# A decoder layer whose first norm turns the raw rows by a diagonal of scales

**Trace summary.** How to read it: one execution, slowest core, us unless ns; L and a number is a source line. 1 busy time by engine, 2 the same in 40 slices (tenths; PEclk the granted TensorE clock), 3 DMA queues, 4 the chain that set the end, 5 groups by cost and what they waited for, 6 DMA issues and landing times.

```text
span 531.4 us, 7968 instructions
## 1 busy us (share of the span) xinstructions
PE 494.1 (93%) x3276; PEld 313.4 (59%) x3276; DVE 242.5 (46%) x393; ACT 176.6 (33%) x258; POOL 15.2 (3%) x29
## 2 busy tenths in 40 slices
PE   4999999969989999999988999999999898988993
PEld 2997998748757888888876534333333242423341
DVE  6757777556533529445647823151314040413143
ACT  2744555754690425355136210110111010200113
POOL 6500000000000000000000000000000000000000
PEclk9999999979985999999998899999999998999997
DMA  8994444440440066192969379999999999999921
GB/s 290 339 336 160 160 159 158 159 158 1 159 158 0 2 231 244 51 389 71 426 241 427 136 302 422 422 421 422 421 419 421 422 422 422 421 423 421 422 120 80
DMA packets 34236, 144.25 MB, mean 271 GB/s; under 512 B 2145, under 2 KB 4209, under 8 KB 21922
## 3 DMA queue, kind: packets, MB, share of 16 engines
q1 hardware_dynamic: 33666, 142.62, 68.0%
q0 software_dynamic: 544, 1.26, 0.8%
HBM read 142.83 MB, written 1.05 MB: 271 GB/s over the span
## 4 chain that ended last, share of the span: by engine, by line
PE 72%; DMA 13%; DVE 6%; ACT 5%; issue 2%; SPq 1%; DVEq 0%; ACTq 0%
PE bank L1368 26%; PE bank L1609 23%; DMA ring<-in_moe_w 13%; PE bank L1355 10%; PE bank L1620 2%; PE bank L1600 2%; DVE ring_lo L799 1%; PE bank L1491 1%; PE bank L1492 1%; DVE work L1280 1%; DMA work<-in_norm_mix_gain 1%; PE bank L1326 1%; PE bank L1466 1%; ACT diff L617 1%; PE bank L1678 1%
## 5 line engine op out<-in xcount | busy, mean ns | idle before, releaser
L1609 PE MATMUL bank<-ring,work 128*32 128x512 f32 x1536 | 171.9, 599 | 7.2 <-DMA ring<-in_moe_w 6.4
L1609 PEld LDWEIGHTS bank<-ring,work 128*32 128x32 f32 x1536 | 47.5, 110 | 116.5 <-issue 102.3
L799 DVE TENSOR_TENSOR ring_lo<-ring,w_hi 128x2048 fp32r<-128x2048 f32 x38 | 86.5, 2295 | 25.6 <-ACT w_hi L560 25.6
L560 ACT ACTIVATE w_hi<-ring 128x2048 fp32r<-128x2048 f32 x37 | 70.3, 1909 | 70.3 <-PE bank L1368 42.6
L1368 PE MATMUL bank<-w_hi,x_hi 128*128 128x512 f32 x144 | 39.4, 395 | 0.4 <-DVE work L850 0.4
L1280 DVE SCALAR_TENSOR_TENSOR work<-bank,st,work 128x512 f32<-128x512 f32 x8 | 9.0, 1126 | 65.0 <-PE bank L1609 65.0
L1368 PE MATMUL bank<-w_hi,x_lo 128*128 128x512 f32 x144 | 38.6, 390 | 0.0
L1368 PE MATMUL bank<-ring_lo,x_hi 128*128 128x512 f32 x144 | 38.5, 390 | 0.0
L1368 PEld LDWEIGHTS bank<-w_hi,x_hi 128*128 128x128 f32 x144 | 26.5, 188 | 6.8 <-issue 1.4
L1368 PEld LDWEIGHTS bank<-w_hi,x_lo 128*128 128x128 f32 x144 | 27.0, 188 | 5.7
L1368 PEld LDWEIGHTS bank<-ring_lo,x_hi 128*128 128x128 f32 x144 | 27.0, 188 | 5.7
(11 more groups left out here) (281 smaller groups left out, 597.2 us busy)
## 6 DMA issues: line engine op xcount, KB each, us to landing
ring<-in_moe_w SPq DMA_DIRECT2D x96, 1024.0 KB, 14.6
ring<-in_w_in SPq DMA_DIRECT2D x13, 2048.0 KB, 8.1
ring<-in_w_out SPq DMA_DIRECT2D x2, 2048.0 KB, 10.9
ring<-in_w_in SPq DMA_DIRECT2D x2, 1024.0 KB, 9.1
ring<-in_w_up_b SPq DMA_DIRECT2D x1, 2048.0 KB, 7.4
ring<-in_w_up_c SPq DMA_DIRECT2D x1, 2048.0 KB, 7.4
ring<-in_w_up_a SPq DMA_DIRECT2D x1, 2048.0 KB, 8.1
h_sb<-in_x SPq DMA_DIRECT2D x2, 512.0 KB, 4.0
```

Source lines behind the costliest of these rows:

```text
L560: act.activation(hi(q), raw(q), ACT.Copy).then_inc(w_hi_ready, 1)
L799: dve.tensor_tensor(lo(q), raw(q), hi(q).bitcast(F32), ALU.subtract).then_inc(w_lo_ready, 1)
L1609: ins = pe.matmul(bank[cols, dst, :], lhsT[:, k, first + j * STRIP:first + (j + 1) * STRIP], rhs[e][:, k, :], start=(k == 0), stop=(k == n ...
```

**Timings so far.**

- time, median of 3 runs: 532.65 us (532.55 to 533.38)
- the profiled execution's own time: 533.18 us
- its span in the profile: 531.4 us
- PE busy: 494.1 us (93%)
- DVE / ACT / POOL busy: 242.5 / 176.6 / 15.2 us
- DMA queues 1 / 0 (share of 16 engines): 68.0% / 0.8%
- granted TensorE clock, mean: 0.965

**Reference program.**

```python
def rms_norm(x, g):
    y = x * lax.rsqrt(jnp.mean(x * x, axis=-1, keepdims=True) + EPS)
    return y * g

xn = rms_norm(x, norm_mix_gain)            # (256, 1024)
proj = xn @ w_in                           # w_in: (1024, 7168)
# split into u_A v_A | q_B k_B v_B | q_C k_C v_C | gate logits; three mixing branches
# (spatial gating with gmlp_w_s, differential attention, stick-breaking attention),
# gated sum, @ w_out, residual; then norm, a top-2 mixture of 16 experts, residual, final norm
```

**Change tried.** The gain comes as eight rows of 128 and is turned into eight columns by one small transpose. Each tile's scales are put on a diagonal (ident times scale), and the raw rows are multiplied by that diagonal as the moving operand, which turns and scales them at once; each tile has its own chain from square sum to diagonal. The gain is applied where the turned blocks are copied (scale of the copy, scalar of the remainder), one block of 256 columns at a time. TensorE begins with five matmuls of constants into a bank not otherwise used then. The small loads are issued after chunk 1, and VectorE's set-up of constants and ScalarE's second table load come after the first splits.

```diff
@@ -209,7 +209,8 @@
         col_rows = late[:, 2 * T:6 * T].rearrange("p (i t) -> p i t", i=2)
         scratch = work[:, 4096:5120]
         gated_up = scratch.rearrange("p (a n) -> p a n", a=TT)
-        gain_row = work[0:1, 0:D]
+        gain_rows = work[0:KD, 0:P]
+        rs_diags = xn[:, :, 0:P]
 
         gain = sb("gain", [P, D])
         sub_gain = sb("sub_gain", [P, 1])
@@ -262,7 +263,8 @@
         ws_masked = sem("ws_masked")
         bias_scaled, bias_masked = sem("bias_scaled"), sem("bias_masked")
         act_stat, dve_stat = sem("act_stat"), sem("dve_stat")
-        gain_spread, xn_ready = sem("gain_spread"), sem("xn_ready")
+        head_mean, head_rs, head_diag = sem("head_mean"), sem("head_rs"), sem("head_diag")
+        gain_turned, gain_ready = sem("gain_turned"), sem("gain_ready")
         turned = sem("turned")
         turn_taken_a, turn_taken_d = sem("turn_taken_a"), sem("turn_taken_d")
         ws_turned, wsT_ready = sem("ws_turned"), sem("wsT_ready")
@@ -348,6 +350,7 @@
         SSB, MSB, RSB = 56, 64, 72
         SSV, MSV, RSV = 80, 82, 84
         COLS, SLOTS, SLOT0, GATES = 100, 104, 108, 110
+        MIX_GAIN = 116
 
         def col(c, n=1):
             return st[:, c:c + n]
@@ -403,7 +406,7 @@
         def _(sp):
             for a in range(TT):
                 sp.dma_start(h_sb[:, a, :], x[0, a * P:(a + 1) * P, :]).then_inc(ld_x[a], 16)
-            sp.dma_start(gain_row, norm_mix_gain).then_inc(ld_gain, 16)
+            sp.dma_start(gain_rows, norm_mix_gain.rearrange("a (k p) -> (a k) p", p=P)).then_inc(ld_gain, 16)
             def load(slots, matrix, idx, landed):
 
                 for b in range(2):
@@ -502,7 +505,7 @@
             def rows(ap):
                 return ap.partition_broadcast(P)
 
-            pool.wait_ge(first_half, 16)
+            pool.wait_ge(*full_at(1))
             pool.dma_start(ws, gmlp_w_s[0].rearrange("g t s -> t g s")).then_inc(ld_ws, 16)
             small = [(lam_in[:, :, :], rows(diff_lambda[0])), (v_gain[:, :], rows(gmlp_v_gain[0])),
                      (sub_gain[:, :], diff_subln_gain[0].rearrange("(p a) -> p a", a=1)),
@@ -538,18 +541,19 @@
                 act.activation(dst, src, ACT.Sqrt).then_inc(act_stat, 1)
 
             act.preload_act_table_set("sqrt_and_others")
-            for a in range(TT):
-                act.wait_ge(ld_x[a], 16)
-                if a:
-                    act.wait_ge(act_stat, a)
-                square_sum(h_sb[:, a, :], col(SS + a), D)
-            sqrt(col(RS, TT), col(MS, TT), 2)
-            for g in range(4):
-                act.wait_ge(turned, g + 1)
-                act.activation(x_hi[:, 2 * g:2 * g + 2, :], bank[:, SC + g, :].rearrange("p (k t) -> p k t", t=T),
-                               ACT.Copy).then_inc(turn_taken_a, 1)
-
-            act.preload_act_table_set("natural_log_exp_and_others")
+            act.wait_ge(ld_x[0], 16)
+            square_sum(h_sb[:, 0, :], col(SS), D)
+            act.wait_ge(head_mean, 2)
+            act.activation(col(RS), col(MS), ACT.Sqrt).then_inc(head_rs, 1)
+            act.wait_ge(ld_x[1], 16)
+            act.wait_ge(act_stat, 1)
+            square_sum(h_sb[:, 1, :], col(SS + 1), D)
+            sqrt(col(RS + 1), col(MS + 1), 2)
+            act.wait_ge(gain_ready, 1)
+            for k in range(KD):
+                act.wait_ge(turned, k // 2 * 2 + 2)
+                act.activation(x_hi[:, k, :], bank[:, SC + k // 2, k % 2 * T:(k % 2 + 1) * T], ACT.Copy,
+                               scale=col(MIX_GAIN + k)).then_inc(turn_taken_a, 1)
 
             def split_hi(q):
                 if q >= NU:
@@ -561,6 +565,7 @@
 
             for q in (1, 2):
                 split_hi(q)
+            act.preload_act_table_set("natural_log_exp_and_others")
 
             def proj(c, half):
                 split_hi(2 * c + half + 3)
@@ -804,6 +809,28 @@
             dve.wait_ge(consts_dve, 2)
             for h in range(BH):
                 dve.tensor_scalar(b_bias[:, h, :], dist, -SLOPES[h], None, ALU.mult).then_inc(bias_scaled, 1)
+            dve.wait_ge(act_stat, 1)
+            dve.tensor_scalar(col(MS), col(SS), 1.0 / D, EPS, ALU.mult, ALU.add).then_inc(head_mean, 1)
+            dve.wait_ge(head_mean, 1)
+            dve.reciprocal(col(MS), col(MS)).then_inc(head_mean, 1)
+            dve.wait_ge(ident_ready, 1)
+            dve.wait_ge(head_rs, 1)
+            dve.tensor_scalar(rs_diags[:, 0, :], ident[:, :], col(RS), None, ALU.mult).then_inc(head_diag, 1)
+            dve.wait_ge(gain_turned, 1)
+            dve.tensor_copy(col(MIX_GAIN, KD), bank[:, UP, 0:KD]).then_inc(gain_ready, 1)
+            dve.wait_ge(act_stat, 2)
+            mean_inverse(col(MS + 1), col(SS + 1), D)
+            dve.wait_ge(act_stat, 3)
+            dve.tensor_scalar(rs_diags[:, 1, :], ident[:, :], col(RS + 1), None, ALU.mult).then_inc(head_diag, 1)
+            dve.wait_ge(*unit_at(0))
+            dve.tensor_copy(hi(0), raw(0)).then_inc(w_hi_first, 1)
+            for k in range(KD):
+                dve.wait_ge(turn_taken_a, k // 2 * 2 + 2)
+                dve.scalar_tensor_tensor(out=x_lo[:, k, :], in0=bank[:, SC + k // 2, k % 2 * T:(k % 2 + 1) * T],
+                                         scalar=col(MIX_GAIN + k), in1=x_hi[:, k, :].bitcast(F32),
+                                         op0=ALU.mult, op1=ALU.subtract).then_inc(turn_taken_d, 1)
+            split_lo(0)
+            split_lo(1)
             dve.tensor_copy(col(SLOT0), dist[:, 0:1])
             dve.tensor_scalar(desc, iota[:, 0:E], -1.0, float(E), ALU.mult, ALU.add)
             dve.tensor_scalar(base_e[:, 0:FIRST], iota[:, 0:FIRST], float(J), -1.0, ALU.mult, ALU.add)
@@ -819,23 +846,6 @@
             dve.wait_ge(consts_dve, 3)
             for row, expert in ((XB, 1), (YA, 2), (YB, 3)):
                 dve.memset(plan_f[:, row, 0:1], float(expert))
-            dve.wait_ge(act_stat, 2)
-            mean_inverse(col(MS, TT), col(SS, TT), D)
-            dve.wait_ge(act_stat, 3)
-            dve.wait_ge(gain_spread, 2)
-            for a in range(TT):
-                dve.scalar_tensor_tensor(out=xn[:, a, :].rearrange("p (b n) -> p b n", b=2),
-                                         in0=h_sb[:, a, :].rearrange("p (b n) -> p b n", b=2), scalar=col(RS + a),
-                                         in1=bank[:, PJ:PJ + 2, :], op0=ALU.mult, op1=ALU.mult).then_inc(xn_ready, 1)
-            dve.wait_ge(*unit_at(0))
-            dve.tensor_copy(hi(0), raw(0)).then_inc(w_hi_first, 1)
-            for g in range(4):
-                dve.wait_ge(turn_taken_a, g + 1)
-                dve.tensor_tensor(x_lo[:, 2 * g:2 * g + 2, :],
-                                  bank[:, SC + g, :].rearrange("p (k t) -> p k t", t=T),
-                                  x_hi[:, 2 * g:2 * g + 2, :].bitcast(F32), ALU.subtract).then_inc(turn_taken_d, 1)
-            split_lo(0)
-            split_lo(1)
 
             def ws_turn(_):
                 dve.wait_ge(ws_turned, 1)
@@ -1321,23 +1331,25 @@
         @block.tensor
         def _(pe):
             pe.wait_ge(pool_step, 2)
+            pe.wait_ge(ident_ready, 1)
+
+            for i in range(5):
+                pe.matmul(bank[:, UP + 1, 0:T], ident[:, :], ones[:, :].unsqueeze(1).to_broadcast([P, 2, P]),
+                          start=True, stop=True)
             pe.wait_ge(ld_gain, 16)
-            for b in range(2):
-                pe.matmul(bank[:, PJ + b, :], ones[0:1, :], gain_row[:, b * CW:(b + 1) * CW], start=True, stop=True)\
-                  .then_inc(gain_spread, 1)
-            pe.wait_ge(ident_ready, 1)
+            pe.transpose(bank[:, UP, 0:KD], gain_rows, ident[0:KD, 0:KD]).then_inc(gain_turned, 1)
+
             for a in range(TT):
-                pe.wait_ge(xn_ready, a + 1)
+                pe.wait_ge(head_diag, a + 1)
                 for k in range(KD):
-                    ins = pe.transpose(bank[:, SC + k // 2, (k % 2) * T + a * P:(k % 2) * T + (a + 1) * P],
-                                       xn[:, a, k * P:(k + 1) * P], ident[:, :])
-                    if a and k % 2:
+                    ins = pe.matmul(bank[:, SC + k // 2, (k % 2) * T + a * P:(k % 2) * T + (a + 1) * P],
+                                    h_sb[:, a, k * P:(k + 1) * P], rs_diags[:, a, :], start=True, stop=True)
+                    if a:
                         ins.then_inc(turned, 1)
-            pe.wait_ge(turn_taken_a, 4)
 
             def ws_turn(_):
                 pe.wait_ge(ws_masked, 1)
-                pe.wait_ge(turn_taken_d, 4)
+                pe.wait_ge(turn_taken_d, KD)
                 for g in range(NG):
                     ins = pe.transpose(bank[:, TR, g * P:(g + 1) * P], ws[:, g, :], ident[:, :])
                 ins.then_inc(ws_turned, 1)
@@ -1346,12 +1358,12 @@
 
                 parts = ((hi(q), x_hi), (hi(q), x_lo), (lo(q), x_hi))
                 for part, (w, xp) in enumerate(parts):
-                    if q == 0 and part == 1:
```

(3 more changed lines are left out.)

**Forecast.** VectorE was taken as the front's next limit: the first projection's third part at 17.0 us against 21.50 gains 4.5 us, carried to the end less about 0.2 us, giving 528.3 us, range 526.9 to 530.0 us.

**Effect.** Run time went down by 0.92%.

The kernel after takes 528.03 us (median of 4 executions, 526.67 to 528.49) against 533.01 us in the runs beside it: ratio 0.9908, 95% interval 0.9882 to 0.9934. The prediction was 528.3 us. The profiled execution took 528.49 us, its span is 526.7 us.

The account below looks back on a forecast made before the run.

Parts of the forecast that it names:

- the spreading and the full-width multiplies: Gain row's two spreading matmuls and normalising multiplies, in the first 24 us; removing them lets x_hi and w_hi meet 4 us earlier.
- the third part of the first projection: TensorE's projection step behind the first weight remainder (2.46 us); forecast at 17.0 us against 21.50, a gain of 4.5 us.
- The eight remainders: VectorE's narrower remainders before the first weight remainder: estimated 3.0 us instead of 2.48, because each pays its own start.
- the turns of the raw rows by the diagonal: TensorE's real matmuls of 2048 columns before the projection: 7.5 us at the spreading matmuls' rate, ending near 13.7 us.
- a slow first projection: First two projection parts at the slow rate of their first sixteen matmuls: about 2 us of gain lost, called unlikely.
- the chain is TensorE's own work, or transfers released by it: Everything behind the first projection's third part: the shift should carry to the end, less about 0.2 us.
- the later small loads, if they matter, collide with weight chunks: Strongest way to slower: mask late for the spatial weights' turn, costing more than 4.3 us, ending near 534.0 us; slower 0.04.

**Why the prediction was right, and the step that was missing.**

Main cause of the measured gain: two halves of the change that, in these kernels, only work together. The new front (norm chain, diagonal, constants) lets TensorE reach its second chunk of projection some 4 to 5 us earlier, and the later small loads let chunk 1, the second 2 MB chunk of the weights, arrive 3 to 4 us earlier, so that it is there. With the small loads alone moved the kernel took 532.33 us (ratio 1.0002 to the kernel before); with all but that move 532.56 us (ratio 1.0007); with both 528.03 and, repeated, 528.45 us (0.9908 and 0.9922).

- That the spreading and the full-width multiplies come off the path, and VectorE's rounding, remainders and weight remainder become the limit. Right: the chain of the kernel after is the landing of the first weight half at 9.56 us, then 1.23, 3.14 and 2.21 us of VectorE, and the third part of the first projection, which needs that weight remainder, starts at 16.20 us instead of 21.50; 17.0 was forecast. The eight remainders took 3.22 us against an estimate of 3.0. Most of the 0.8 us between 17.0 and 16.20 is the landing, for which the forecast took 10.21 us. That is GpSimd's start behind the landing (0.28 us behind VectorE's in the two traces that show both), and the rest is chance: a second traced execution of the same kernel had the landing at 10.81 us and the third part at 17.45.
- That the turns of the raw rows by the diagonal, as real matmuls, take 7.5 us at the slow rate and end near 13.7 us, just ahead of the remainders. They took 3.84 us and ended at 10.72 us, since TensorE had its quick rate by then. Without the five constant matmuls that TensorE begins with they took 5.41 us and the kernel 529.57 us, so the constants give 1.1 to 1.5 us by the medians, not quite clear of noise, and most of the gain does not depend on them.
- That the constant matmuls make a slow first projection unlikely. The projection was quick: its second part took 2.08 us against 2.52 in the kernel before. But it took 2.08 us without the constants too, so they were not what made it so. What they can speed up is the turns, and not every time. In the first trace five constants took 4.20 us, the last of them quick, and the turns behind them 3.84 us. In a trace of the same front with early small loads they took 4.63 us, and the turns 5.92 us; in the second trace of the kernel after the five also took 4.63 us, but the turns were quick. The Trainium skill, TensorE: Matmul & The Clock Gate, section "What's actually happening", says that the point at which the quick rate comes shifts from run to run; these traces agree, 4.20 against 4.63 us for the same five matmuls from the same start, 1.72 us.
- That behind this the chain is TensorE's own work, or transfers released by it, so that the shift carries to the end. This is the step that failed, although the time came out: the shift was 5.30 us at the third part, 5.20 at the first attention scores and 4.7 us of the span. It carries only while chunk 1's transfer, issued near 3 us and released by nothing that TensorE does, arrives in time. The kernel before had 2.8 us to spare there: ScalarE's two roundings of chunk 1 began at 22.04 us, its copy out of the projection bank behind them, for which TensorE's second chunk waits, ended at 26.24, and that second chunk began only at 29.18. A front 5 us shorter uses that up. With the small loads left early, chunk 1 landed at 21.51 us, two roundings, a table load and a copy stood behind it on ScalarE, and TensorE could start only at 27.30 us, after 1.45 us of waiting.
- That the later small loads, if they matter, collide with weight chunks. They were counted as a risk, whose 534.0 us is worked out from no row, and not as a term of the gain. The gain needs their move: early, they held the queues at 206 GB/s in 18 to 20 us where the kernel after moves 390. That the total came out without this term is luck, as the change had the move in it. The risk itself did not come: the spatial weights were masked by 26.23 us, before their turn at 35.50.

The price of the missing step is read from the two kernels with early loads. Early loads alone cost 4.1 us against the repeated kernel after by the medians (532.56 against 528.45 us, on two chips) and 4.5 us by the ratios to the kernel before. With ScalarE's 1.28 us table load moved ahead as well, so that it no longer stood in that row, it was 2.4 us (530.86). The traces fit the 2.8 us that the kernel before had to spare: with early loads TensorE's second chunk began 1.9 us earlier than in the kernel before, with the table load also out of the row 2.7 us earlier, and with late loads 5.2 and 4.0 us earlier in the two traces.

What stays open: chunk 1's lateness accounts for 2.1 or 3.3 us of the 4.1 (TensorE's second chunk at 27.30 us against 25.23 and 23.98 in the two traces of the kernel after). The traced execution with early loads took 531.43 us, 1.1 below its own median, and the second trace of the kernel after 529.54 us, 1.1 above its own. The matmuls of the first gather behind the router vary by up to 1.4 us between traces; which of these makes up the rest of the medians was not seen. The later place of VectorE's set-up of constants was not tried alone.

**What to carry to other kernels.**

When a front gets shorter, put a date on every transfer that does not depend on it, and compare it with the new time at which it is needed: the slack of the old trace (here 29.18 against 22.04 us, less what ScalarE does in between, which leaves 2.8 us) is the most that the shortening can return while that transfer comes no earlier. Small loads that nobody needs soon belong behind the big one that somebody does; and a table load, or any other fixed cost, should not stand in an engine's order between a late arrival and the work that waits for it.

**What the runs showed of the hardware.**

- Small loads cost more than their bytes. The 0.74 MB that were served ahead of chunk 1 are 1.9 us at 380 GB/s (an estimate from the traces), and chunk 1 came 3.6 us later behind the first half (12.0 against 8.4 us). In the stretch of small packets the rate was 206 GB/s with the DMA engines' share at 1.18, and the weights' own packets took about 133 ns instead of 87. In the kernel after the same dip stands at 26 to 30 us (248 GB/s), where nothing waits for the weight chunk behind it.
- TensorE had lost its quick rate after a wait of 1.49 us (granted clock 0.5 to 0.6 behind it, in the kernel before with constants in front), while it kept the quick rate across one of 1.40 us in the second trace of the kernel after (the sixteen matmuls behind it took 2.18 us) and across one of 1.45 us in the kernel with small loads early (2.15 us). What decides between them is not shown.
- In the first microseconds the column of the granted clock reads 1.00 though the same matmuls take nearly twice as long as in a quick stretch (1057 ns for each recorded piece of the spreading in the kernel before, 587 ns with constants in front): there the duration of a matmul tells the rate, not the column.
